# Compressed attention scores in fewer matrix products, with a longer chain of small steps behind them

## What was changed

For each chunk the kernel before adds the distances in PSUM with a product of the identity (line 1764) and then runs, per head, one matmul with 32 columns of the keys' high part and one with 32 columns of the low part into the same PSUM columns. The kernel after stores high and low parts side by side and runs one matmul of 64 columns per head; VectorE adds the low half and the distances, then the high half, before it takes the minimum. The product with the slopes and the product with the normalising coefficient go from VectorE to GpSimd, whose queue until then held the scaling of the unit probabilities alone. The chain's steps become events of their own, spread over slots 4 to 13 of the chunk (SC to TC was 3 to 7 before), and the OC products come in slot 15. The first selected-branch product now opens bank ON of group 0, and OC of group 0 adds to it. SC keeps bank 2 and TC goes to bank 3. For chunk 0, whose events stand in a list of their own, the new steps follow directly behind each other.

```diff
@@ -110,6 +110,13 @@
 HEAD_FILL = {NSA: 24, DIFF: 4, FOX: 4}
+def opens(n):
+    q, kb = STEPS[n]
+    kind, g, i, blocks = group_of(q)
+    return kind == "slc" and g == 0 and kb == 0
 def has_pv(m, q):
...
@@ -160,16 +167,24 @@
         head = 40
         for i in range(1, TT):
-            put(per * i + 3, "SC", i)
-            put(per * i + 5, "CN", i)
-            put(per * i + 7, "TC", i)
+            put(per * i + 4, "SC", i)
+            put(per * i + 5, "SCV", i)
+            put(per * i + 6, "SCM", i)
+            put(per * i + 7, "SCA", i)
+            put(per * i + 8, "CN", i)
+            put(per * i + 9, "CNM", i)
+            put(per * i + 12, "TC", i)
+            put(per * i + 13, "TCH", i)
+            put(per * i + 13, "TCL", i)
+        for i in range(TT):
+            for g in range(2):
+                put(per * i + t_lag + 10, "OC", i, g)
         for q in range(16):
             kind, g, i, blocks = group_of(q)
             end = 4 * q + 3
             put(4 * q + 2, "C", 4 * q + 1)
             put(4 * q + 4, "C", 4 * q + 3)
-            if kind == "slc":
-                put(end + t_lag + 2, "OC", i, g)
             for kb in range(blocks):
                 n = STEPS.index((q, kb))
...
@@ -312,9 +327,11 @@
                 plan(("OH", e[1]), 2)
             elif e[0] in ("SC", "TC"):
-                plan((e[0], e[1]), 2 if e[1] else spare)
-            elif e[0] == "OC":
-                plan(("ON", e[1], e[2]), 2 + e[2])
+                plan((e[0], e[1]), (2 if e[0] == "SC" else 3) if e[1] else spare)
+            elif e[0] == "VA" and opens(e[1]):
+                plan(("ON", group_of(STEPS[e[1]][0])[2], 0), 2)
+            elif e[0] == "OC" and e[2]:
+                plan(("ON", e[1], 1), 3)
             elif e[0] == "TA":
                 plan_t(("TA", e[1]))
...
         V = at("V", [P, TT, S], f32, RA + 48 * KB)
-        biasC = at("biasC", [P, TT, 8, 32], f32r, RA + 24 * KB)
+        biasC = at("biasC", [P, TT, 32], f32, RA + 24 * KB)
...
         ksq = at("ksq", [HD, HD], f32, RM + 11 * KB)
-        kc_hh = at("kc_hh", [P, 2, 32], f32r, RM + 14 * KB)
-        kc_l = at("kc_l", [P, 2, 2, 32], f32r, RM + 14 * KB + 512)
+        kc_hl = at("kc_hl", [P, 2, 2, 2, 32], f32r, RM + 14 * KB)
...
@@ -796,7 +814,8 @@
                     act.wait_ge(kss_ready, 1)
                     inv_rms(rstd[0:HD, 0:1], kss[:, :], HD)
                 elif part == 2:
-                    take_hi(("KCT",), kc_hh[:, :, :], bank(("KCT",))[:, 0:64].rearrange("p (g n) -> p g n", g=2), par[:, C_KG:C_KG + 1])
+                    take_hi(("KCT",), kc_hl[:, :, :, 0, :],
+                            bank(("KCT",))[:, 0:64].rearrange("p (g n) -> p g n", g=2).unsqueeze(2).to_broadcast([P, 2, 2, 32]), par[:, C_KG:C_KG + 1])
                     full(act, ("F",))
...
@@ -900,10 +919,10 @@
                         nc.scalar.activation(gate[:, j, :], ps[b][:, :], ACT.Tanh, scale=0.5).then_inc(psum_free[b], 1)
                     elif what == "W":
                         split(j, e[2])
...
@@ -1295,16 +1314,18 @@
                         nc.vector.tensor_copy(otok[:, i % 2, h * P:(h + 1) * P], ps[b][:, 0:P]).then_inc(psum_free[b], 1)
                     elif what == "WL":
                         split(j, e[2])
-                    elif what == "SC":
+                    elif what == "SCV":
                         full(dve, ("SC", j))
                         b = place[("SC", j)][0]
-                        src = ps[b][:, 0:256].rearrange("p (g r n) -> p r g n", g=2, r=4)
+                        src = ps[b][:, :].rearrange("p (g r a n) -> p a r g n", g=2, r=4, a=2)
                         cm = cmx[:, :].rearrange("p (r g) -> p r g", g=2)
-                        link(nc.vector.tensor_reduce(cm, src, AX.X, ALU.min))
-                        nc.vector.tensor_tensor(pc[:, j % 2], src, cm.unsqueeze(3).to_broadcast([P, 4, 2, 32]), ALU.subtract).then_inc(psum_free[b], 1)
+                        pj = pc[:, j % 2]
+                        dist = biasC[:, j, :].unsqueeze(1).unsqueeze(1).to_broadcast([P, 4, 2, 32])
+                        link(nc.vector.tensor_tensor(pj, src[:, 1], dist, ALU.add))
+                        nc.vector.tensor_tensor(pj, src[:, 0], pj, ALU.add).then_inc(psum_free[b], 1)
                         free(dve, ("SC", j))
-                        pv = pc[:, j % 2].rearrange("p r g n -> p (r g) n")
-                        nc.vector.tensor_tensor(pv, pv, slope_c[:, :].unsqueeze(2).to_broadcast([P, 8, 32]), ALU.mult).then_inc(pc_scaled, 1)
+                        link(nc.vector.tensor_reduce(cm, pj, AX.X, ALU.min))
+                        nc.vector.tensor_tensor(pj, pj, cm.unsqueeze(3).to_broadcast([P, 4, 2, 32]), ALU.subtract).then_inc(pc_less, 1)
                     elif what == "CN":
...
                             link(nc.vector.tensor_scalar(crl[:, :], crl[:, :], valid[:, 0:1], None, ALU.mult))
-                        link(nc.vector.tensor_tensor(ccoef[:, :].rearrange("p (r g) -> p r g", g=2), crl[:, :].rearrange("p (r g) -> p r g", g=2),
-                                                     gsm[:, j, 0:8].rearrange("p (g r) -> p r g", g=2), ALU.mult))
-                        nc.vector.tensor_tensor(pv, pv, ccoef[:, :].unsqueeze(2).to_broadcast([P, 8, 32]), ALU.mult).then_inc(pc_ready, 1)
+                        nc.vector.tensor_tensor(ccoef[:, :].rearrange("p (r g) -> p r g", g=2), crl[:, :].rearrange("p (r g) -> p r g", g=2),
+                                                gsm[:, j, 0:8].rearrange("p (g r) -> p r g", g=2), ALU.mult).then_inc(ccoef_ready, 1)
                     elif what == "SUB":
...
@@ -1456,18 +1476,27 @@
             nc.gpsimd.tensor_copy(distD[:, :], stage[:, K_D:K_D + S])
             nc.gpsimd.tensor_copy(distW[:, :], stage[:, K_W:K_W + S])
             nc.gpsimd.tensor_copy(causal[:, :], stage[:, K_M:K_M + P])
-            for h in range(8):
-                nc.gpsimd.tensor_copy(biasC[:, :, h, :], stage[:, K_DC:K_DC + P].rearrange("p (t n) -> p t n", t=TT))
-            nc.gpsimd.memset(kc_l[:, :, :, :].bitcast(f32), 0.0)
+            nc.gpsimd.tensor_copy(biasC[:, :, :], stage[:, K_DC:K_DC + P].rearrange("p (t n) -> p t n", t=TT))
+            nc.gpsimd.memset(kc_hl[:, :, :, :, :].bitcast(f32), 0.0)
             nc.gpsimd.memset(vc_hl[:, :, :, :].bitcast(f32), 0.0)
             nc.gpsimd.tensor_copy(sel[:, :], stage[:, K_SEL:K_SEL + 8])
             nc.gpsimd.memset(fT[:, :].bitcast(f32), 0.0).then_inc(const_ready, 1)
-            for j, u in enumerate(units_of(NSA)):
-                p = scores_at(NSA, j, span(u)[1])
-                pool.wait_ge(coef_ready, j // 2 + 1)
-                nc.gpsimd.tensor_scalar(p, p, coef[:, j:j + 1], None, ALU.mult).then_inc(pn_scaled, 1)
+            for e in EVENTS[NSA]:
+                if e[0] == "C":
+                    pool.wait_ge(coef_ready, e[1] // 2 + 1)
+                    for j in (e[1] - 1, e[1]):
+                        p = scores_at(NSA, j, span(units_of(NSA)[j])[1])
+                        nc.gpsimd.tensor_scalar(p, p, coef[:, j:j + 1], None, ALU.mult).then_inc(pn_scaled, 1)
+                elif e[0] in ("SCM", "CNM"):
+                    j = e[1]
+                    pv = pc[:, j % 2].rearrange("p r g n -> p (r g) n")
+                    if e[0] == "SCM":
+                        pool.wait_ge(pc_less, j + 1)
+                        nc.gpsimd.tensor_tensor(pv, pv, slope_c[:, :].unsqueeze(2).to_broadcast([P, 8, 32]), ALU.mult).then_inc(pc_scaled, 1)
+                    else:
+                        pool.wait_ge(ccoef_ready, j + 1)
+                        nc.gpsimd.tensor_tensor(pv, pv, ccoef[:, :].unsqueeze(2).to_broadcast([P, 8, 32]), ALU.mult).then_inc(pc_ready, 1)
...
@@ -1761,11 +1790,9 @@
                                 free(pe, key)
                         bk = begin(("SC", j))
-                        nc.tensor.matmul(bk[:, 0:256], identr[:, :], biasC[:, j].rearrange("p h n -> p (h n)"), start=True, stop=False)
                         for h in range(8):
-                            dst = bk[:, 32 * h:32 * h + 32]
-                            nc.tensor.matmul(dst, q_hl[:, h, rows], kc_hh[:, h // 4], start=False, stop=False)
-                            ins = nc.tensor.matmul(dst, q_hl[:, h, rows], kc_l[:, h // 4, h % 2], start=False, stop=h == 7)
+                            ins = nc.tensor.matmul(bk[:, 64 * h:64 * h + 64], q_hl[:, h, rows], kc_hl[:, h // 4, h % 2].rearrange("p a n -> p (a n)"),
+                                                   start=True, stop=True)
                         done(("SC", j), ins)
...
                             free(pe, ("TC", j))
-                        bk = begin(("ON", j, e[2]))
-                        nc.tensor.matmul(bk[:, :], vc_hl[:, e[2]].rearrange("p r c -> p (r c)"), pcT[:, :], start=True, stop=False).then_inc(pct_used, 1)
+                        bk = begin(("ON", j, 1)) if e[2] else bank(("ON", j, 0))
```

(20 more changed lines are left out.)

## The computation

```python
a = rms_norm(x, attn_norm_g)
(nq, nkv, ngate, dq, dk, dv, fq, fk, fv, ff, mg) = split(a @ w_in)   # S=512 tokens, D=1024
# mixer A, per chunk of 128 tokens; 8 heads in 2 groups g of 4 heads r, head_dim 64, 31 compressed blocks n
dist_c = tpos[:, None] - cmp_end[None, :]
s_c = einsum('btgrd,bngd->bgrtn', qg, k_cmp)
s_c = s_c - slope[g, r] * dist_c
p_c = masked_softmax(s_c, dist_c >= 0)
o_c = einsum('bgrtn,bngd->btgrd', p_c, v_cmp)
o_s = attention over the selected blocks (8 of 8: all causal keys), with the same slopes
o_w = attention over a sliding window of 256 keys, with the same slopes
o_a = sigmoid(gate_c) * o_c + sigmoid(gate_s) * o_s + sigmoid(gate_w) * o_w
# mixers B (differential attention) and C (forgetting attention)
merged = sum over the 3 mixers of sigmoid(mg_m) * (o_m @ w_br[m])
h = x + merged @ w_o
h = h + conv_ffn(rms_norm(h, ffn_norm_g))   # d_ff 2816, causal conv of width 3, gelu * gate
```

## Baseline

| what | value |
|---|---|
| median of 3 runs | 976.08 us (975.51 to 976.84) |
| the profiled execution | 978.79 us, span of its trace 977.0 us |
| TensorE (PE) busy, whole span | 958.5 us (98%) |
| VectorE (DVE), ScalarE (ACT), GpSimd (POOL) busy | 559.8, 426.2, 209.8 us |
| attention of NSA, 88 to 200 us of the span | PE 106.42, DVE 90.08, ACT 79.37, POOL 63.19 us busy of 112 |
| DVE steps of the compressed branch, 128x256 each | 408 to 426 ns, five per chunk |
| POOL multiplication of one unit's probabilities, line 1470 | 602 to 1573 ns by width, 64 of them |

### Its profile

How to read it: one execution, slowest core, us unless ns; L and a number is a source line. 1 busy time by engine, 2 the same in 40 slices (tenths; PEclk the granted TensorE clock), 3 DMA queues, 4 the chain that set the end, 5 groups by cost and what they waited for, 6 DMA issues and landing times.

```text
span 977.0 us, 12185 instructions
## 1 busy us (share of the span) xinstructions
PE 958.5 (98%) x4625; PEld 794.5 (81%) x4625; DVE 559.8 (57%) x1063; ACT 426.2 (44%) x770; POOL 209.8 (21%) x250
## 2 busy tenths in 40 slices
PE   6999999999999999999999999999999999999998
PEld 5787877788888888888888888888888888888887
DVE  6737787864366895546567454655655665522113
ACT  5335776754256653445777333423222322221110
POOL 3000457640001112212455220121112121100000
PEclk9999999999999999999999999999999999999999
DMA  6512110112222212222211242223222322232222
GB/s 237 219 44 86 45 44 1 43 45 86 87 89 85 87 44 87 86 87 87 81 50 44 87 172 87 87 89 123 91 87 87 121 95 86 87 117 99 87 87 86
DMA packets 13691, 86.33 MB, mean 88 GB/s; under 512 B 1473, under 2 KB 1985, under 8 KB 4289
## 3 DMA queue, kind: packets, MB, share of 16 engines
q1 hardware_dynamic: 13632, 85.55, 24.2%
HBM read 83.44 MB, written 2.10 MB: 88 GB/s over the span
## 4 chain that ended last, share of the span: by engine, by line
PE 89%; DVE 7%; ACT 2%; issue 2%; DMA 0%; SPq 0%; ACTq 0%; DVEq 0%
PE ps L1531 22%; PE ps L1533 22%; PE ps L1532 22%; PE ps L1715 10%; PE ps L1559 4%; PE ps L1672 1%; PE ps L1671 1%; PE ps L1700 1%; DVE prob_n L1232 1%; DVE wl L1013 1%; PE ps L1586 1%; DVE ptn_l L1267 1%; PE ps L1793 1%; PE ps L1795 1%; DVE prob L1232 1%
## 5 line engine op out<-in xcount | busy, mean ns | idle before, releaser
L1013 DVE TENSOR_TENSOR wl<-raw,wh 128x512 fp32r<-128x512 f32 (+2 forms) x118 | 173.5, 1475 | 136.4 <-ACT wh L701 133.8
L701 ACT ACTIVATE wh<-raw 128x2048 fp32r<-128x2048 f32 (+1 forms) x58 | 109.4, 1886 | 157.9 <-PE ps L1533 140.3
L1531 PE MATMUL ps<-aT_h,wh 128*128 128x512 f32 (+1 forms) x376 | 146.7, 390 | 0.8 <-DVE aT_l L1022 0.8
L1532 PE MATMUL ps<-aT_l,wh 128*128 128x512 f32 (+1 forms) x376 | 146.4, 389 | 0.0
L1533 PE MATMUL ps<-aT_h,wl 128*128 128x512 f32 (+1 forms) x376 | 146.4, 389 | 0.0
L1531 PE MATMUL ps<-wh,aT_h 128*128 128x512 f32 x256 | 102.0, 398 | 0.0
L1533 PE MATMUL ps<-wh,aT_l 128*128 128x512 f32 x256 | 100.0, 391 | 0.0
L1532 PE MATMUL ps<-wl,aT_h 128*128 128x512 f32 x256 | 99.8, 390 | 0.0
L1514 POOL TENSOR_TENSOR gl<-gl,rstdT 128x512 f32<-128x512 f32 x22 | 44.5, 2022 | 234.5 <-ACT gl L987 234.5
L1470 POOL TENSOR_SCALAR prob_n<-prob_n,coef 128x384 f32<-128x384 f32 (+3 forms) x64 | 67.7, 1071 | 114.6 <-DVE coef L1249 114.3
L1531 PEld LDWEIGHTS ps<-aT_h,wh 128*128 128x128 f32 (+1 forms) x376 | 70.0, 186 | 16.5 <-issue 1.0
(11 more groups left out here) (250 smaller groups left out, 1796.1 us busy)
## 6 DMA issues: line engine op xcount, KB each, us to landing
raw<-wblk SPq DMA_DIRECT2D x72, 1024.0 KB, 4.7
x<-x SPq DMA_DIRECT2D x4, 512.0 KB, 5.2
w_sb<-w SPq DMA_DIRECT2D x1, 2048.0 KB, 9.2
hid<-x SPq DMA_DIRECT2D x1, 2048.0 KB, 7.7
out<-outt SPq DMA_DIRECT2D x8, 256.0 KB, 2.0
stage<-consts SPq DMA_DIRECT2D x1, 708.5 KB, 4.7
later<-consts SPq DMA_DIRECT2D x1, 448.0 KB, 5.4
par<-params SPq DMA_DIRECT2D x1, 204.5 KB, 8.3
```

What stands on the lines that cost most here:

```text
L701: nc.scalar.activation(wh[b % 2][:, 0:n], raw[b % RING][:, 0:n], ACT.Copy).then_inc(hi_ready, 4)
L1013: ins = nc.vector.tensor_tensor(wl[b % RING][:, cols], raw[b % RING][:, cols], wh[b % 2][:, cols].bitcast(f32), ALU.subtract)
L1531: nc.tensor.matmul(dst, a_h, b_h, start=start, stop=False)
L1532: nc.tensor.matmul(dst, a_h, b_l, start=False, stop=False)
```

## Measured

Change in run time: +0.79%.

The kernel after takes 984.1 us, a median of 4 runs (982.07 to 984.8), against 975.99 us for the kernel before (975.51 to 976.84): the ratio is 1.0079, 95% interval 1.0061 to 1.0096. It is slower, by about 8 us. Its profiled execution took 984.37 us, with a span of 982.6 us. (The execution of before that is profiled above, 978.79 us, shows a granted clock of 0.996; of 23 others, those at 978.6 to 979.5 us show 0.996 or 0.997, and those around 976 us 0.998 to 1.00.)

What follows compares the result with a forecast made beforehand. The prediction took TensorE to bound the kernel, with VectorE second. It summed 3.7 + 2.0 + 1.0 - 1.5 = 5.2 us less, giving 970.9 us, with a range from 967.0 to 974.8.

Steps and rivals of the forecast that it cites:

- the term for GpSimd: GpSimd's queue scaling the unit probabilities: eight added multiplications of about 1 us may delay transposes; 1.5 us back, VectorE's pace included.
- strongest case for a slower kernel: VectorE sets the slots' pace and GpSimd's multiplications delay transposes about 1 us each, eight times: about 978.5 us; slower 0.09.
- 1 us in its favour for the clock: Granted clock dipped behind two score groups, losing 2.2 us of full-speed work; a shorter narrow group may spare 1 us.
- 0.9 us saved per score group: TensorE's compressed score groups: each falls from 1.81 to 0.9 us with 8 matmuls; four groups save 3.7 us.
- the condition that 64 columns start as close together as 32: Score matmuls on TensorE: 64 columns also start 0.11 us apart if loading the weights, not the columns, sets the pace.
- The wait at the transposition: TensorE's 2.0 us wait for the chain before the transposition should end with twelve slots for the chain; 2.0 us gained.
- VectorE's load was level: VectorE gets two additions and gives up two multiplications of the same 128x256 size, which is level.

## Review

### Why the prediction was wrong

The prediction was 970.9 us, faster; the kernel took 984.1 us against 976.0 before, slower by about 8 us.

**The main cause is the place of one small step in GpSimd's queue.** GpSimd works through its queue in order: in chunk 1 it stood idle from 126.9 to 127.6 us although the slope step's data were there. The change put the multiplication with the slopes (0.62 us) behind two scalings of unit probabilities whose coefficients were not there yet. So in chunk 1 it started 2.5 us after its data were there, and ScalarE stood for 2.2 to 2.7 us in each of chunks 1 to 3, at an exp for which it waited, with exps behind it that could have run. VectorE then waited for those, 6.2 us in chunks 1 to 3, and TensorE for VectorE, up to 3.3 us at a time. ScalarE had stood at this exp before the change too, 2.2, 0.9 and 2.0 us, but then VectorE waited only 0.3 us for exps behind it. With this step put ahead of the two scalings, and nothing else changed, the kernel took 974.4 us: 9.7 us less, and 0.2 to 0.3% less than the kernel before; VectorE then waited 1.4 us for exps. With the step back on VectorE it took 975.2 us; with the other new GpSimd step, the normalisation, back on VectorE instead, 985.5 us.

**The step of the prediction that failed** is the term for GpSimd: eight multiplications of about 1 us each in a queue that scales the probabilities, so that "transposes may now and then wait for it; I count 1.5 us back". It priced GpSimd's busy time and looked only at the engine that consumes the scalings. The wait came where GpSimd's result is consumed in the chain, at ScalarE. Of the 13.2 us between forecast and measurement 9.7 us go with the place of the slope step; the other 3.5 us are gains that were counted and did not come, told below. The prediction's strongest case for a slower kernel had the right queue and the wrong victim: no wait of TensorE in the trace after is for the scalings. The multiplications themselves were cheaper than counted: 0.62 us each on GpSimd, against 0.42 us on VectorE, a ratio of 1.5. The Trainium skill, "GPSIMD Engine Reference", section 3.1, gives a ratio of 1.96 for a two-input elementwise operation of 2048 elements, larger than these. The slower engine is not what made the kernel slow: the quickest kernel of this study has both steps on GpSimd.

**The delay did most of the damage, and the clock added to it.** Between the profiled executions with the slope step late and early, 982.6 and 971.9 us of span, lie 10.7 us. In these two, TensorE's idle time in the attention of the first mixer differs by 13.2 - 8.5 = 4.7 us, and 5.7 us of full speed were lost at 1.2 GHz behind the waits. That is an account of one pair of executions and does not price the clock by itself. Of the four executions of the kernel after, one had a mean granted clock of 0.998 instead of 0.993 and took 982.07 instead of 984.37 us: about 0.005 x 982 = 5 us less lost at the lower clock gave back 2.3 us, by this one pair. It is still 7.7 us over the kernel with the slope step first. The prediction counted 1 us in its favour for the clock, from two dips in the profiled execution of before, which took 978.79 us at a mean clock of 0.996, but it took its sum off the median of 976.08 us. That term had hardly any ground: of 23 other executions of that kernel, the 15 from 975.45 to 977.07 us, like those that the median goes by, have a mean granted clock of 0.998 to 1.00.

**TensorE's saved work was sized right, and worth less than its size.** The prediction counted 0.9 us saved per score group. A group went from 1.81 to 0.80 us, 4.0 us for four such groups; the 3.7 us counted (a slip for 4 x 0.9 = 3.6) came close, and the condition that 64 columns start as close together as 32 held. But with both multiplications on VectorE, where the change is only the merged matmuls, the additions and the new slots, the kernel took 976.6 us, a ratio of 0.9994 (0.9984 to 1.0004): no gain. TensorE's idle time in the attention of the first mixer rose from 5.6 us in the profile of before to 11.1 us; 4.8 us of it are waits for VectorE to read a score bank, which were 0.8 us before. With each score matmul run twice, on top of the kernel with the slope step first, 3.6 us more of TensorE work cost 2.2 us.

**The wait at the transposition went as forecast in chunks 1 to 3, and came back in chunk 0.** There the new steps follow each other directly, and TensorE waits 1.9 us at the transposition, for a bank that ScalarE empties only after its exp. Before the change it did not wait there. ScalarE's exp now starts 0.75 us later (95.22 against 94.47 us), and TensorE, with a shorter score group, is at the transposition 1.3 us earlier; the 2.0 us counted as gained were nearly all given back.

**VectorE's load was level, as forecast, and its relief seems to be what pays.** Each multiplication is 4 x 0.42 = 1.7 us of VectorE work. From both on VectorE to one on GpSimd the time falls from 976.6 to 975.2 us, with the other one on GpSimd too, in the right order, to 974.4 us.

Open is whether the late slope step could be hidden by a longer chain. With the exp two slots later ScalarE hardly waited, but TensorE waited 6.6 us at the transposition (982.4 us); with the transposition later too it waited 4.3 us at the product with the compressed values (981.5 us). Most of these waits seem to come from the slots that the two runs chose: in the first, TensorE waited 1.8 us even in chunk 3, where the exp had not waited at all. So it is shown that the place of the slope step costs the time; that ScalarE's queue is what hands the delay on is read from the trace, and no run tested it alone.

### What to carry to other kernels

When a step moves to an engine with spare time, don't price its duration: read in that engine's queue what stands ahead of it and when that can start, and then which in-order queue stands still until the step is done. An engine with time to spare can deliver late, and reordering its queue can be worth more than the move. And before a profile's clock dips enter a sum, see whether the median's executions have them.

### What was not expected of the hardware

The narrow score matmuls cost the same with 64 columns as with 32, which the prediction had put as a condition: 0.80 us for eight, 0.10 us each, against 0.11 us. And a wait of TensorE can cost more than its length: behind the wait of 3.26 us in chunk 1 the granted clock was 0.50, the 1.2 GHz level, over 134 to 138 us and came back to 1.00 by 140 us, so that 2 x (0.50 + 0.50 + 0.34) = 2.7 us of full speed were lost besides; how much of that reached the end is not shown. With the slope step first, where no wait of TensorE in this stage exceeds 1.82 us, the granted clock over 88 to 210 us is 1.00. But the length of a wait alone does not decide it: in the profile of before, where none exceeds 1.54 us, the clock fell to a mean of 0.70 and 0.74 over two stretches of 4 us, behind waits of 0.29 and 0.36 us and the 32-column score matmuls.
